# Turning the gathered rows in the middle of an expert's products, with a second buffer, and fetching the residual rows one step sooner

## What was changed

On TensorE the turns of the next block's gathered rows stand directly behind those of the activations, between the two parts of the up and gate products, instead of behind the second part. xgT has two buffers, taken in turn; the second is the half of `band` that is free in the expert loop. On VectorE the scaling into xgT comes first in the step, and the two copies of weights follow each other. To free that half of `band`, the halves of final_g are loaded straight to where they are used, `fgh`, which moves from `xr` to the other half of `band`; two copies by VectorE go. On GpSimd, step b fetches the x2 rows of block b instead of block b - 1, and issues that fetch behind the root of block b - 2 instead of ahead of it.

```diff
--- before.py
+++ after.py
@@ -213,7 +213,7 @@
         p2 = [RE[:, 2048:3072], RE[:, 3072:4096]]
 
         xg = [RD[:, 512 * q:512 * q + 512] for q in range(AHEAD)]
-        xgT = RD[:, 2048:2560]
+        xgT = [RD[:, 2048:2560], band[:, 2:4, :].rearrange("p h n -> p (h n)")]
         actT = RD[:, 2560:2816]
         actb = RD[:, 2816:3072]
         yb = [RD[:, 3072:3584], RD[:, 3584:4096]]
@@ -223,7 +223,7 @@
         counts_i = xr[:, 416:418].bitcast(I32)
         down1 = RD[:, 6144:8192].rearrange("p (k n) -> p k n", k=FK)
         upgate1 = W[:, 3 * SLOT:3 * SLOT + KD * FF].rearrange("p (k g n) -> p k g n", k=KD, g=2)
-        fgh = xr[:, 512:1024]
+        fgh = band[:, 0:2, :].rearrange("p h n -> p (h n)")
 
         def slot_up(s):
             return W[:, s * SLOT:s * SLOT + KD * FF].rearrange("p (h k n) -> p h k n", h=2, k=KD // 2)
@@ -454,7 +454,6 @@
         fg_in = sem("fg_in")
 
         g2x = g2e[:, :].rearrange("p (h c) -> p c h", h=2).unsqueeze(3)
-        fgb = band[:, :, :].rearrange("p h n -> p (h n)")
 
         def bc(ap, shape):
             return ap.to_broadcast(shape)
@@ -584,7 +583,9 @@
                     load_up(1)
                     load_gate(1)
                     load_down(1)
-                    sp.dma_start(fgb, t["final_g"].rearrange("(o d) -> o d", o=1).to_broadcast([P, D])).then_inc(fg_in, 16)
+                    for h in range(2):
+                        sp.dma_start(fgh[HALF * h:HALF * h + HALF], t["final_g"].rearrange("(o d) -> o d", o=1)[:, 512 * h:512 * h + 512]
+                                     .to_broadcast([HALF, 512])).then_inc(fg_in, 16)
 
             load_up(2)
             load_gate(2)
@@ -737,13 +738,14 @@
                 gather(b + AHEAD)
                 if b >= 3:
                     x_out_rows(b - 3, row_out[(b - 3) % RING])
-                if b >= 1:
-                    x_in_rows(b - 1)
                 if b >= 2:
                     root(b - 2)
+                if b == 1:
+                    x_in_rows(0)
+                if b >= 1:
+                    x_in_rows(b)
 
             def finish(n):
-                x_in_rows(n - 1)
                 x_out_rows(n - 3, last_out)
                 root(n - 2)
                 x_out_rows(n - 2, last_out)
@@ -1376,10 +1378,10 @@
                 at = slice(b, b + 1) if isinstance(b, int) else bass.ds(b, 1)
                 return pe.value_load(stab[0:1, 0, at], min_val=0, max_val=(SLOTS - 1) * SLOT)
 
-            def up_gate(base, part):
+            def up_gate(base, part, xT_b):
 
                 for k in range(4 * part, 4 * part + 4):
-                    x = xgT[:, P * (k % 4) + HALF * (k // 4):P * (k % 4) + HALF * (k // 4) + HALF]
+                    x = xT_b[:, P * (k % 4) + HALF * (k // 4):P * (k % 4) + HALF * (k // 4) + HALF]
                     near = W[:, bass.ds(base + FF * k, 2 * KD * FF)].rearrange("p (g n) -> p g n", g=2)[:, :, 0:FF // 2]
                     pe.matmul(bank(2)[0:HALF].rearrange("p (g n) -> p g n", g=2), x, near, start=k == 0, stop=k == KD - 1)
                     ins = pe.matmul(bank(2)[HALF:P], x, upgate1[:, k].rearrange("p g n -> p (g n)"), start=k == 0, stop=k == KD - 1)
@@ -1417,12 +1419,12 @@
                     pe.wait_ge(ex_a, b)
                 pe.wait_ge(ex_xTe, b1)
                 pe.wait_ge(ex_cu, half)
-                up_gate(base, 0)
+                up_gate(base, 0, xgT[q % 2])
                 if not first:
                     aT(b)
+                xT((q + 1) % AHEAD, got)
                 pe.wait_ge(ex_cu, full)
-                up_gate(base, 1).then_inc(ex_u, 1)
-                xT((q + 1) % AHEAD, got)
+                up_gate(base, 1, xgT[q % 2]).then_inc(ex_u, 1)
                 if not first:
                     down(bank(4 + (1 - q % 2)), prev, b, None if isinstance(freed, int) and freed <= 0 else freed)
 
@@ -1919,6 +1921,9 @@
                 first = isinstance(b, int) and b == 0
                 if not isinstance(b, int):
                     b, b1, less, less2, landed = [dve.snap(v) for v in (b, b1, less, less2, landed)]
+                dve.wait_ge(ex_xT, b1)
+                dve.tensor_tensor(xgT[q % 2].rearrange("p (c h n) -> p c h n", c=4, h=2), bank(0).rearrange("p (c h n) -> p c h n", c=4, h=2),
+                                  bc(g2x, [P, 4, 2, HALF]), ALU.mult).then_inc(ex_xTe, 1)
                 if not first:
                     base, loads = tables(b)
                     act_mul(b)
@@ -1928,10 +1933,6 @@
                     src = W[:, bass.ds(base, 2 * KD * FF)].rearrange("p (g k n) -> p g k n", g=2, k=KD)[:, :, :, FF // 2:FF]
                     dst = upgate1.rearrange("p k g n -> p g k n")
                     dve.tensor_copy(dst[:, :, 0:4], src[:, :, 0:4]).then_inc(ex_cu, 1)
-                dve.wait_ge(ex_xT, b1)
-                dve.tensor_tensor(xgT.rearrange("p (c h n) -> p c h n", c=4, h=2), bank(0).rearrange("p (c h n) -> p c h n", c=4, h=2),
-                                  bc(g2x, [P, 4, 2, HALF]), ALU.mult).then_inc(ex_xTe, 1)
-                if not first:
                     dve.tensor_copy(dst[:, :, 4:8], src[:, :, 4:8]).then_inc(ex_cu, 1)
                 if not isinstance(b, int) or b >= 3:
                     rows_scale(xv[(q + 1) % RING], less2)
@@ -1941,9 +1942,7 @@
             dve.wait_ge(idx_ok, 1)
             step(0, 0)
             step(0, 1)
-            dve.wait_ge(fg_in, 16)
-            dve.tensor_copy(fgh[0:HALF], fgb[0:HALF, 0:512])
-            link(dve.tensor_copy(fgh[HALF:P], fgb[HALF:P, 512:1024]))
+            dve.wait_ge(fg_in, 32)
             step(0, 2)
             step(0, 3)
             with dve.Fori(1, EXPERTS // 4) as j:
```

## What the kernel has to compute

```python
def hierarchical_moe(h, gw, gb, ew, eb, w_gate, w_up, w_down):
    ...
    def expert_block(args):
        tok, e = args
        xb = h_ext[tok]
        act = jax.nn.silu(xb @ w_gate[e]) * (xb @ w_up[e])
        return act @ w_down[e]

    yb = lax.map(expert_block, (tok_pad.reshape(n_blocks, MOE_BLOCK), blk_e))
    yb = yb.reshape(P, D) * w_pad[:, None].astype(h.dtype)
    return jnp.zeros((T + 1, D), h.dtype).at[tok_pad].add(yb)[:T]
...
        x = x + hierarchical_moe(h2, group_router_w[l], group_router_b[l], expert_router_w[l],
                                 expert_router_b[l], w_gate[l], w_up[l], w_down[l]).reshape(B, L, D)
    return rms_norm(x, final_g)
```

## The kernel as it stood

| | us |
|---|---|
| median of 3 runs | 1199.96 |
| lowest, highest | 1197.88, 1200.42 |
| the profiled execution, its own time | 1201.27 |
| its span in the profile | 1199.5 |
| PE busy (share of the span) | 1133.8 (95%) |
| DVE busy | 585.9 (49%) |
| ACT busy | 356.9 (30%) |
| POOL busy | 418.7 (35%) |

### Its profile

How to read it: one execution, slowest core, us unless ns; L and a number is a source line. 1 busy time by engine, 2 the same in 40 slices (tenths; PEclk the granted TensorE clock), 3 DMA queues, 4 the chain that set the end, 5 groups by cost and what they waited for, 6 DMA issues and landing times.

```text
span 1199.5 us, 16952 instructions
## 1 busy us (share of the span) xinstructions
PE 1133.8 (95%) x5082; PEld 545.4 (45%) x5083; DVE 585.9 (49%) x1349; ACT 356.9 (30%) x719; POOL 418.7 (35%) x359
## 2 busy tenths in 40 slices
PE   5999999998999999996899999988999999999993
PEld 5898444455456666655333333322333333333331
DVE  3560019953565665446354545433445454545552
ACT  3221100025665555412232222222222222223231
POOL 0110099940000001101235454444344545454442
PEclk9999999999999999998999999998999999999998
DMA  8127212012321111178782999999889999999701
GB/s 261 25 36 136 49 31 40 1 70 74 126 104 53 53 53 54 53 309 296 296 311 39 390 369 370 410 410 415 339 311 377 398 413 387 405 413 374 290 21 40
DMA packets 91581, 257.98 MB, mean 215 GB/s; under 512 B 38851, under 2 KB 56010, under 8 KB 66926
## 3 DMA queue, kind: packets, MB, share of 16 engines
q1 hardware_dynamic: 66564, 235.04, 51.1%
q0 software_dynamic: 19232, 21.06, 6.5%
q10 hardware_dynamic: 5706, 0.92, 0.4%
HBM read 253.77 MB, written 35.13 MB: 241 GB/s over the span
## 4 chain that ended last, share of the span: by engine, by line
PE 73%; DMA 11%; issue 5%; DVE 3%; ACT 2%; POOL 2%; DVEq 2%; ACTq 0%; SPq 0%; POOLq 0%
PE psum L1384 19%; PE psum L1079 14%; PE psum L1403 9%; PE psum L1277 9%; DMA RD<-x_rows,tabx 7%; PE psum L1076 4%; PE psum L1222 3%; DMA W<-in_w_gate 3%; PE psum L1242 3%; PE psum L1074 3%; PE psum L1370 2%; PE psum L1233 2%; DVEq L1888 1%; PE psum L1391 1%; PE psum L1306 1%
## 5 line engine op out<-in xcount | busy, mean ns | idle before, releaser
L1384 PE MATMUL psum<-W,RD 128*64 (+1 forms) x800 | 369.4, 605 | 18.4 <-DVE RD L1932 17.4
L1385 PE MATMUL psum<-W,RD 128*64 128x512 f32 x800 | 369.4, 605 | 0.0
L1384 PEld LDWEIGHTS psum<-W,RD 128*64 128x64 f32 x800 | 105.7, 138 | 231.5 <-issue 225.6
L1403 PE MATMUL psum<-W,RD 128*64 (+1 forms) x400 | 182.3, 598 | 2.0 <-ACT RD L1008 2.0
L1404 PE MATMUL psum<-RD 128*64 128x512 f32 x400 | 182.3, 598 | 0.0
L734 POOL DMA_INDIRECT x_rows<-RD,tabf x48 | 81.6, 1700 | 282.5 <-ACT RD L1016 276.2
L1079 PE MATMUL psum<-W 128*128 128x512 f32 x384 | 166.9, 593 | 0.4 <-ACT W L822 0.4
L1277 PE MATMUL psum<-W,RD 128*128 128x512 f32 x256 | 118.1, 594 | 1.6 <-ACT RD L898 1.1
L1893 DVE TENSOR_TENSOR RD<-psum,RD 128x256 f32<-128x256 f32 x50 | 21.2, 425 | 194.0 <-ACT RD L1004 155.1
L1079 PEld LDWEIGHTS psum<-W 128*128 128x128 f32 x384 | 72.4, 190 | 88.1 <-issue 87.2
L1385 PEld LDWEIGHTS psum<-W,RD 128*64 128x64 f32 x800 | 105.8, 138 | 0.0
(11 more groups left out here) (327 smaller groups left out, 1573.9 us busy)
## 6 DMA issues: line engine op xcount, KB each, us to landing
W<-in_w_up SPq DMA_DIRECT2D x32, 2048.0 KB
W<-in_w_gate SPq DMA_DIRECT2D x32, 2048.0 KB
W<-in_w_down SPq DMA_DIRECT2D x32, 2048.0 KB
W<-in_x SPq DMA_DIRECT2D x16, 512.0 KB, 5.0
W<-in_w_in SPq DMA_DIRECT2D x5, 1024.0 KB, 11.6
W<-in_w_in SPq DMA_DIRECT2D x16, 256.0 KB, 4.4
x_rows<-W SPq DMA_DIRECT2D x8, 512.0 KB, 2.9
h_rows<-RD SPq DMA_DIRECT2D x8, 512.0 KB, 3.8
```

The lines of the kernel that those rows point to most:

```text
L1384: pe.matmul(bank(2)[0:HALF].rearrange("p (g n) -> p g n", g=2), x, near, start=k == 0, stop=k == KD - 1)
L1385: ins = pe.matmul(bank(2)[HALF:P], x, upgate1[:, k].rearrange("p g n -> p (g n)"), start=k == 0, stop=k == KD - 1)
L1403: pe.matmul(out[0:HALF], a, W[:, bass.ds(base + (2 * KD * FF + D * k), 512)], start=k == 0, stop=k == FK - 1)
```

## A guess before measuring

TensorE was taken as nearly always busy in the expert loop, with weight loads the limit around 736 to 830 us. Savings of 7.5 + 4.2 + 1.4 - 2.4 = 10.7 us, taken a little lower, gave 1190 us, range 1184 to 1198.

## On the chip

The edit saved 1.5% of the run time.

| | before | after |
|---|---|---|
| median, us | 1200.19 | 1182.84 |
| lowest, highest | 1197.88, 1204.18 | 1182.57, 1184.99 |
| ratio after / before | | 0.9853, 95% interval 0.9833 to 0.9873 |
| span of the profiled execution | 1199.5 | 1180.8 |
| mean granted TensorE clock | 0.985 | 0.983 |

The kernel became 17.4 us faster; 10 were forecast, and 1184 us was the lower bound of the range.

What follows compares the result with a forecast made beforehand.

Steps and rivals of the forecast that it cites:

- The saving per step: TensorE, expert loop: putting both excursions for turns together saves one 0.15 us restart in each of 50 steps, 7.5 us.
- The small waits: TensorE's eight small waits for VectorE's scaling, where late x2 rows delayed VectorE, go: 4.2 us saved.
- The second buffer: Scaling into xgT done before the weight copy takes 0.7 us each off the first and last weight waits: 1.4 us.
- The weights: Around 736 to 830 us weight loads limit, so 2.4 us of savings there are lost; behind 840 us savings stay.
- The tail: The tail after the expert loop is as before, with no gain or loss.
- The feared way to slower: Only down products (3.6 us) hide SiLU, product and copy; VectorE 0.7 us late in most steps: near 1215 us; slower 0.08.

## Looking back

### Why the prediction had the right direction and too small a gain

A step is the work on one block of 64 token visits in the expert loop, a turn a transpose of a 128 x 128 block on TensorE: two of activations and four of gathered rows in each step, which stood apart before and stand together after.

The main cause of the 17.4 us is that each trip of TensorE from products to turns and back costs about 0.34 us beside the turns themselves, and that the change makes one trip of two in each of 50 steps. The earlier fetch of the x2 rows gives 6.2 us more, and longer waits for weights take 5.5 us back. With the full change but one slice of products between the two groups of turns, the ordinary step went from 11.37 back to 11.72 us and the kernel from 1182.8 to 1196.2 us.

- **The saving per step was mis-sized: 0.15 us were forecast, 7.5 us in all; 0.345 us were measured, some 17 us in 50 steps.** The direction was right, the term wrong. I counted only the slow first product behind the turns (0.57 for 0.42 us), and took the turns' own time as fixed. But the trace of before had the rest: two turns of activations took 0.43 us and four turns of rows 0.68.

```profile
908.55 0.43 PE psum L1391 x2
...
912.57 0.68 PE psum L1370 x4
```

  Two more turns cost 0.25 us, so one costs 0.125, and 0.18 us of each group are there whatever the number of turns. With the restart that is 0.33 us a trip. In the trace of after the six turns take 0.43 + 0.48 = 0.91 us, where they took 0.43 + 0.68 = 1.11.

- **What the fixed cost hangs on.** The products run in pairs on 128 x 64 tiles, the turns on 128 x 128. Earlier in the same trace of before, where products use the whole array, four turns take 0.44 us from their start to the next product (timeline: start us, us):

```profile
479.49 1.88 PE L1277 MATMUL psum<-W,RD 128*128 128x512 f32 x4
481.21 0.60 PE L1233 MATMUL psum<-ident,W 128*128 128x128 f32 x4
481.65 0.59 PE L1277 MATMUL psum<-W,RD 128*128 128x512 f32 x1
```

  That is 0.11 us a turn and no fixed part. And with the turns made as products on 128 x 64 tiles the slow restart was gone (0.42 us). Between products on 64 x 128 tiles ahead and 128 x 128 behind, four turns take 0.59 us, and between products of 128 x 128 they take 0.44 (chain of before, a little earlier and later in the same stretch):

```profile
477.15 1.92 PE psum L1222 x8
479.07 0.59 PE psum L1233 x4
479.65 1.72 PE psum L1277 x4
481.37 0.44 PE psum L1233 x4
```

  All three point to the change of tile form as what costs; what the array does in that time no row shows. The Trainium skill, TensorEngine Tiling (Array Packing), section Key Properties, says that changing the tiling mode, unlike changing the tile alone, drains TensorE; the trace agrees that such a change costs time, about 0.33 us for the way there and back.

- **The small waits: 4.2 us forecast, 6.2 us measured by the length of steps.** They are waits of 0.3 to 0.9 us for VectorE's scaling of the turned rows. The forecast added up TensorE's idle time in eight of them, 4.2 us, and that is right; but the first product behind each takes 0.64 us and not 0.42, which adds 1.8 us, and a ninth longer step adds 0.3. (It also called a wait of 3.6 us in the first steps the largest of all; the largest, 3.9 us, follows the gate weights. Its sum is not touched by that.) Their cause was right. With only the x2 rows fetched a step sooner, all nine went and the kernel took 1195.1 us beside 1200.6. Before, VectorE sat until the rows had landed (chain: start us, us):

```profile
887.49 10.10 DMA RD<-x_rows,tabx
897.60 0.70 DVE RD L1912
...
903.98 0.69 DVE RD L1932
...
904.90 0.64 PE psum L1384
905.55 0.42 PE psum L1384
```

  After, the same transfer takes about as long, and nobody waits for it:

```profile
L708 POOL DMA_INDIRECT RD<-x_rows,tabx x50: 994/1062/1067, 573.8 to 1154.1; - x50
...
who waited for it (us, times):
...
DMA to landing us min/median/max: 2.1/8.8/11.3
```

- **The second buffer was credited with 1.4 us; no such gain shows.** The forecast had the scaling (0.68 us) off TensorE's path once in the start and once in the weight stall. But the first wait of the loop, 3.65 us before, is 3.76 us after. The turns moved together lengthen it to 4.31 us when there is one buffer; the second buffer only takes 0.55 us of that back. With turns together and the early fetch but one buffer, the ratio to before is 0.9854 (0.983 to 0.9878), with the full change 0.9853 (0.9833 to 0.9873): intervals that could hide a gain of 1 or 2 us. In one profiled execution of each, the longer steps together cost 21.2 us without the second buffer and 20.8 us with it. Whether it is worth anything stays open.

- **The weights take back more than forecast: 5.5 us, not 2.4.** That a faster TensorE waits longer where the weight loads are the limit was right. What the steps there (17 to 21, from about 770 to 840 us) take beyond an ordinary step rose from 15.3 to 18.8 us. Two new waits came later, in steps longer by 1.1 and 0.9 us, where ScalarE's copy waits for down weights; its wait grew from 22.7 to 37.5 us. The sum had counted the savings behind 840 us whole, and only the 0.7 us by which the forecast stood below the sum allowed for weights that bind again.

  The stall also costs more than its waits. TensorE's three waits there are 9.6 us before and 13.1 us after, and 5.7 us come on top in both. Behind the wait of 3.9 us in before, the granted clock is 0.50, the lower of the two levels (1.2 GHz), and products start 0.85 us apart, where they start 0.43 us apart at full clock (stretch: us, busy time of PE, PEld, DVE, ACT, POOL, clock, DMA share, GB/s):

```profile
798.50:801.50 3.00, 3.00 (x8) 1.02 (x10) 2.93 (x6) 0.00 (x0) 2.44 (x2) 0.50 1.02 421
```

- **The tail was put at nothing.** The last block and the tail, forecast as before, came out 1.8 us shorter; the start, where half of the buffer's term was to come from, 0.4 us longer. All terms together, against the sum of 10.7 us: 9.1 us more from the trips, 2.0 from the small waits and 1.4 from tail and start, less the 1.4 of the buffer and 3.1 more for the weights, which makes the 18.7 us between the two spans. The misses partly cancel.

- **The feared way to slower did not come, but it was real.** The forecast named it: VectorE late in most steps, and a time near 1215 us. Less work between up and gate and the next step hides VectorE's work. With the turns moved alone, 14 steps and not nine were longer outside the weight stall, by 15.0 us and not 6.2, and the kernel took 1196.1 us beside 1200.6: 4.5 us won of some 17. With the x2 rows early as well, VectorE is ready before SiLU in all 50 steps. So the two parts lift each other: alone they give 4.5 and 5.5 us, together 16.8.

### What to carry to other kernels

Where one kind of instruction interrupts another at intervals, compare two interruptions of different length in the profile: the difference gives the price of one instruction, and what remains is the price of the interruption. Add what the first instruction behind it takes longer. Here the 2-turn and the 4-turn group (0.43 and 0.68 us) gave 0.125 us a turn and 0.18 a trip, and the first product behind added 0.15. Group the interruptions, above all where the tile form changes. Before moving work out of a window that hides another engine's work, first take away what makes that engine late: moving the turns gave 4.5 us with late x2 rows and some 11 us on top of the early fetch.

### What the hardware showed that was not expected

- A trip from fp32 products on 128 x 64 tiles to 128 x 128 turns and back costs 0.33 to 0.35 us beside the turns; between products of 128 x 128, four turns take 0.44 us and no more.
- A 128 x 128 fp32 turn takes 0.12 us in a row of turns; as a pair of identity products on 128 x 64 tiles 0.22 to 0.24 us.
- With the weights streaming at about 400 GB/s an indirect fetch of 64 rows takes 8.8 us in the middle and up to 11.3 us from issue to landing, nearly one step of 11.37 us.
- A product that starts behind a wait takes 0.64 us, where 0.42 is usual. Behind a wait of 3.9 us for weights four products went at a granted clock of 0.50, about 0.85 us apart, where 0.43 is usual; each of the three waits of before for gate weights (2.8 to 3.9 us) made its step 1.9 us longer than the wait itself.
